# A hybrid decoder layer on eight cores: normaliser stored as rows, load stage by single tiles, small block in paired units, last tile in halves

## The edit

- `n_prompt` isn't stored per head any more. GpSimd copies column 256 of the state into `nP` [128, 8] at each head's end (`pool_nP`); in step 69 PE transposes nP to 8 rows of 128 (`pe_nP`), ScalarE copies them (`act_nP`), and SP stores the rows once, in step 70.
- In the load stage the four units of a block are computed tile by tile: `pe_part` does 128 columns of a unit, `pe_claim` at the first of four tiles, the tick at the last. Order and look-ahead of the engines' lists are changed, the small units of block 4 come ahead of tiles 2 and 3, a first Square on ScalarE loads its table, and of the weights k0, u1 and the pool weights wp are issued later, behind more x tiles.
- In step t = 9 both rows of a small block are one unit: oo, zz, qq, kk with 2 x 128 or 2 x 144 columns in one bank, evicted by one ScalarE instruction; the gate product of both rows is one VectorE instruction.
- The last output tile is squared, normalised and stored in two halves; the mean over both is put together on GpSimd.

The diff, cut:

```diff
     if t == 9:
-        return gate_pair(h + 1, 0, 4) + qk_pair("q", h + 1, 4), gate_pair(h + 1, 1, 4) + qk_pair("k", h + 1, 4)
+        return [("oo", h + 1), ("zz", h + 1)], [("qq", h + 1), ("kk", h + 1)]
...
         def dve_load(dve):
             dve_xb(dve, 0)
-            for i in range(18):
-                if i < 17:
+            dve_xnT(dve, 0)
+            dve_xb(dve, 1)
+            dve_xnT(dve, 1)
+            dve_xb(dve, 2)
+            for i in range(2, 18):
+                if 5 <= i < 17:
                     dve_xb(dve, i + 1)
                 dve_xnT(dve, i)
+                if i < 5:
+                    dve_xb(dve, i + 1)
...
+        def pe_part(pe, use, i):
+            x, row, b = use
+            r = i - 2 - 4 * b
+            c0 = TILES[i][0]
+            if r == 0:
+                w_ready(pe, x, row // 2)
+                pe_claim(pe, use)
+            wt = wslot[W_SLOT[(x, row // 2)]]
+            f0 = 128 * (row % 2)
+            for k in range(8):
+                ins = pe.matmul(out=ps[:, bank_of[use], 128 * r:128 * r + 128], lhsT=wt[:, k, f0:f0 + 128], rhs=xnT[:, k, c0:c0 + 128],
+                                start=(k == 0), stop=(k == 7))
+            if r == 3:
+                ins.then_inc(*tick(f"pe_{x}", row, b))
...
+        def pe_both(pe, use):
+            x, h = use
+            c0, n = block_cols(x[0], 4)
+            w_ready(pe, x[0], h)
+            bank = pe_claim(pe, use)
+            wt = wslot[W_SLOT[(x[0], h)]]
+            for dc in range(2):
+                for k in range(8):
+                    ins = pe.matmul(out=ps[:, bank, n * dc:n * dc + n], lhsT=wt[:, k, 128 * dc:128 * dc + 128], rhs=xnT[:, k, c0:c0 + n],
+                                    start=(k == 0), stop=(k == 7))
+            ins.then_inc(*tick(f"pe_{x}", h))
...
+        def pool_nP(pool, h):
+            pool.wait_ge(*is_free(("U", h, 16)))
+            pool.tensor_copy(out=nP[:, 2 * h:2 * h + 2], in_=C_st[h % 2][:, :, 256]).then_inc(*tick("pool_nP", h))
+        def pe_nP(pe):
+            pe_claim(pe, ("nP",))
+            pe.wait_ge(*due("pool_nP", 3))
+            pe.transpose(out=ps[0:8, 7, 0:128], in_=nP[:, :], identity=identf).then_inc(*tick("pe_nP"))
...
+        def act_last(act, half):
+            act.wait_ge(*is_free(("out", 16, half)))
+            act.wait_ge(*due("act_osq", 15 + half))
+            act.activation(out=junk[:, 512 * half:512 * half + 512], in_=xo[16 % NXO][:, 512 * half:512 * half + 512], func=AF.Square,
+                           accum_out=ssq[:, 36 + half:37 + half]).then_inc(*tick("act_osq", 16 + half))
...
         def tensor_program(pe):
             pe_gate(pe, 1)
+            pe_unit(pe, ("u", 0, 4))
+            pe_unit(pe, ("u", 1, 4))
             pe_tile(pe, 2)
-            for b in BL:
-                for i, u in enumerate(units_load(b)):
-                    pe_unit(pe, u)
-                    j = 3 + 4 * BL.index(b) + i
-                    if j < 18:
-                        pe_tile(pe, j)
-                        pe_gate(pe, j - 1)
-                    if j == 17:
-                        pe_gate(pe, 17)
+            pe_unit(pe, ("q", 0, 4))
+            pe_unit(pe, ("q", 1, 4))
+            for i in range(2, 18):
+                us = units_load((i - 2) // 4)
+                if 5 <= i < 17:
+                    pe_tile(pe, i + 1)
+                pe_gate(pe, i)
+                pe_part(pe, us[0], i)
+                if i < 5:
+                    pe_tile(pe, i + 1)
+                pe_part(pe, us[1], i)
+                pe_part(pe, us[2], i)
+                pe_part(pe, us[3], i)
...
         def scalar_program(act):
-            for j in range(6):
-                act_tile(act, j)
-            for b in BL:
-                for i, u in enumerate(units_load(b)):
-                    act_unit(act, u)
-                    j = 6 + 4 * BL.index(b) + i
-                    if j < 18:
-                        act_tile(act, j)
+            act.wait_ge(*due("dve_const", "half"))
+            act.activation(out=rst[:, 79:80], in_=mhalf[:, :], func=AF.Square)
+            act_tile(act, 0)
+            act_tile(act, 1)
+            act_unit(act, ("u", 0, 4))
+            act_unit(act, ("u", 1, 4))
+            act_tile(act, 2)
+            act_unit(act, ("q", 0, 4))
+            act_unit(act, ("q", 1, 4))
+            for i in range(3, 18):
+                act_tile(act, i)
+                if i in (7, 11, 15):
+                    for u in units_load((i - 7) // 4):
+                        act_unit(act, u)
+            for u in units_load(3):
+                act_unit(act, u)
...
         def gpsimd_program(pool):
-            later = {6: ("k", 0), 9: ("u", 1), 14: ("za", 0), 17: ("u", 2)}
+            later = {10: ("k", 0), 14: ("za", 0), 16: ("u", 1), 17: ("u", 2)}
...
-                if i == 12:
+                if i == 17:
                     pool.dma_start(out=wp, in_=wpl.rearrange("p (g i c) -> p g i c", g=4, i=2)).then_inc(*land("wp"))
...
                         if t1 == 16:
                             pool_rstd(pool, h1, SC)
+                            pool_nP(pool, h1)
...
-                        sp.dma_start(out=n_prompt[h1].rearrange("(dc p o) -> p dc o", p=128, o=1), in_=C[:, :, 256:257], **NCD
-                                     ).then_inc(*land(f"Cout{h1 % 2}", h1))
...
+                if s == 70:
+                    sp.wait_ge(*is_free(("nP",)))
+                    sp.dma_start(out=n_prompt.rearrange("h (d p) -> (h d) p", p=128), in_=sn_tok[0:8, 0:128]).then_inc(*land("smallout", "np"))
...
+            for half in range(2):
+                sp.wait_ge(*due("dve_last", half))
+                sp.dma_start(out=y_sample[:, 512 * half:512 * half + 512], in_=xo[16 % NXO][:, 512 * half:512 * half + 512]
+                             ).then_inc(*land(f"xo{16 % NXO}", "out", 16 if half else "first"))
```

More of the change, by code:

```diff
@@ L245, in gates_of, with qk_use @@
 def gates_of(units):
-    return [(u[1], u[2]) for u in units if u[0] == "z"]
+    return [(u[1], u[2]) for u in units if u[0] == "z"] + [(2 * u[1], 4) for u in units if u[0] == "zz"]
+def qk_use(x, h, b):
+    return (x + x, h) if h >= 1 and b == 4 else (x, 2 * h + 1, b)
 def gate_order():
@@ L256, in gate_order @@
         before, after = fill_of(s)
-        for g in gates_of(before + after):
-            order[g] = len(order)
+        for row, b in gates_of(before + after):
+            n = 1 + max(order.values())
+            order[(row, b)] = n
+            if b == 4:
+                order[(row + 1, b)] = n
     return order
@@ L804, in pe_unit @@
                 pe_nout(pe)
+            elif len(use) == 2:
+                pe_both(pe, use)
             else:
@@ L907, in act_unit, with dve_gate_both @@
                 act_nout(act)
+        def dve_gate_both(dve, h):
+            i = OZ[(2 * h, 4)]
+            dve.wait_ge(*is_free(("zz", h)))
+            dve.scalar_tensor_tensor(out=yT[:, 8 + 2 * h:10 + 2 * h, TP:TP + 128], in0=tho[i % 2][:, 0:256].rearrange("p (d t) -> p d t", t=128),
+                                     scalar=1.0, in1=zs[i % 2][:, 0:256].rearrange("p (d t) -> p d t", t=128),
+                                     op0=ALU.add, op1=ALU.mult).then_inc(*tick("dve_gate_y", i))
         def dve_gate_y(dve, row, b):
@@ L1483, in scalar_program @@
                     act_out(act, s - 56)
-            for j in range(15, 17):
-                act_out(act, j)
+                if s == 69:
+                    act_nP(act)
+            act_out(act, 15)
+            act_last(act, 0)
+            act_last(act, 1)
         def vector_program(dve):
@@ L1505, in vector_program @@
                         dve_S(dve, h, t)
-                for g in gates_of(before):
-                    if any(u[0] == "o" for u in before):
-                        dve_gate_y(dve, *g)
+                for u in before:
+                    if u[0] == "zz":
+                        dve_gate_both(dve, u[1])
                 if s >= 56:
@@ L1534, in vector_program @@
                         dve_H5(dve, h3, SC)
-                for g in gates_of(before):
-                    if not any(u[0] == "o" for u in before):
-                        dve_gate_y(dve, *g)
+                for u in before:
+                    if u[0] == "z":
+                        dve_gate_y(dve, u[1], u[2])
                 for g in gates_of(after):
@@ L1540, in vector_program @@
             dve_out_norm(dve, 14)
[L1541 to L1544, removed]
+            dve_out_add(dve, 15, 0)
+            dve_out_add(dve, 15, 1)
+            dve_out_norm(dve, 15)
+            dve_out_add(dve, 16, 0)
+            dve_out_add(dve, 16, 1)
+            dve_last_norm(dve, 0)
+            dve_last_norm(dve, 1)
         def gpsimd_program(pool):
@@ L1631, in gpsimd_program @@
                             pool_rstd(pool, h1, SC)
+                            pool_nP(pool, h1)
                 if s >= 56:
                     pool_out(pool, s - 56)
```

(4 more changed lines are left out.)

55 lines of the change are left out of this document (49 added, 6 removed).

## What the kernel has to compute

```python
xn = rms_norm(h, norm_w)
proj = xn @ w_in                                  # u, z_a, q, k, v, o, z_b (1024 each), i, f (4 each)
pooled, pool_rows = causal_multiscale_pool(u_a, pool_prev, pos0)      # windows 2, 4, 8, 16 on four channel groups
y_a = einsum(pooled, w_pool) * pool_scale * silu(z_a)
# mLSTM, 4 heads of 256, chunk by chunk (one chunk of 8 for the sample sequences):
num = inter * (q @ C) + s @ v;  qn = inter * (q @ n) + sum(s);  h = num / max(|qn|, exp(-m_t))
C_new = decay * C + k^T (w_end * v);  n_new = decay * n + sum(w_end * k)
y_b = layernorm(h) * mhln_w * sigmoid(o) * silu(z_b)
out = rms_norm(h + concat(y_a, y_b) @ w_out, normf_w)
```

## Baseline

| | |
|---|---|
| median of 3 runs | 756.01 us (748.45 to 758.92) |
| the profiled execution | 759.8 us; its span (core 2) 758.3 us |
| spans of cores 0 to 7 | 728.3, 727.2, 758.3, 751.3, 733.1, 730.1, 757.1, 746.5 us |
| busy on core 2 | PE 685.5 us (90%), DVE 408.4 (54%), ACT 326.4 (43%), POOL 179.0 (24%) |
| chain that ended last, core 2 | PE 73%, DMA 16%, issue 4%, DVE 3%, ACT 2% |
| stores of n_prompt | 4 of 1.0 KB, median 17.4 us from issue to landing on core 2, 12.3 on core 0 |

### One profiled run, no edit

One profiled execution on the slowest core, in us unless ns is written; L12 is line 12 of the kernel. 1 busy time (PEld: TensorE's weight loads), 2 busy tenths in 40 slices (PEclk: granted clock), 3 DMA queues, 4 the chain that ended last, 5 costly groups with the idle time before them and its releaser, 6 DMA issues.

```text
span 758.3 us, 15876 instructions; the slowest of 8 cores (727.2 to 758.3 us)
## 1 busy us (share of the span) xinstructions
PE 685.5 (90%) x4454; PEld 396.1 (52%) x4528; DVE 408.4 (54%) x933; ACT 326.4 (43%) x685; POOL 179.0 (24%) x401
## 2 busy tenths in 40 slices
PE   1899999999999899989779999897999779999994
PEld 1654454455544566655446665565666435555541
DVE  2862626355474365655535656564654337676742
ACT  2752433323332455564345665464654234343311
POOL 2530000000000223333313423332324212332210
PEclk9999999999999999999979999999999799999997
DMA  8996115051110234436944435864336965666494
GB/s 200 276 239 105 19 29 98 1 85 29 30 45 13 43 110 112 113 103 78 87 111 112 113 101 87 121 128 112 100 97 46 145 196 189 195 202 208 148 77 173
DMA packets 51892, 84.85 MB, mean 112 GB/s; under 512 B 5190, under 2 KB 40130, under 8 KB 51794
## 3 DMA queue, kind: packets, MB, share of 16 engines
q1 hardware_dynamic: 46338, 64.41, 31.2%
q0 software_dynamic: 5472, 19.42, 19.4%
HBM read 75.83 MB, written 27.85 MB: 137 GB/s over the span
## 4 chain that ended last, share of the span: by engine, by line
PE 73%; DMA 16%; issue 4%; DVE 3%; ACT 2%; SPq 1%; POOL 0%; DVEq 0%; ACTq 0%; POOLq 0%
PE ps L748 41%; PE ps L1325 13%; PE ps L1048 6%; DMA reg_a<-sC 5%; DMA yT<-xp 4%; DMA wslot<-wo 3%; DMA xnT<-xp 2%; DMA C_sample<-reg_a 2%; PE ps L768 2%; PE ps L1170 2%; PE ps L1179 2%; PE ps L1217 1%; PE ps L1222 1%; PE ps L1052 1%; PE ps L1286 1%
## 5 line engine op out<-in xcount | busy, mean ns | idle before, releaser
L748 PE MATMUL ps<-xnT,wslot 128*128 128x512 bf16 (+2 forms) x1864 | 376.3, 350 | 10.3 <-ACT reg_t L886 4.3
L748 PEld LDWEIGHTS ps<-xnT,wslot 128*128 128x128 bf16 x1920 | 171.3, 99 | 168.4 <-issue 13.6
L1325 PE MATMUL ps<-wslot,yT 128*128 128x512 bf16 x529 | 124.7, 388 | 7.3 <-DMA wslot<-wo 3.9
L1262 POOL TENSOR_TENSOR stt<-stt,mhalf 128x1 f32<-128x1 f32 x68 | 39.0, 574 | 310.3 <-DVE stt L1255 310.3
L1325 PEld LDWEIGHTS ps<-wslot,yT 128*128 128x128 bf16 x544 | 53.5, 100 | 68.3 <-issue 13.4
L1296 DVE SCALAR_TENSOR_TENSOR yT<-ps,mh,yT 128x128 bf16<-128x128 bf16 x136 | 41.5, 345 | 80.0 <-PE ps L1286 80.0
L1048 PE MATMUL ps<-wslot,xnT 128*128 128x256 bf16 (+1 forms) x464 | 60.9, 275 | 12.0 <-ACT reg_t L888 11.4
L1100 DVE SCALAR_TENSOR_TENSOR reg_a<-ps,EX,cst 128x128 bf16<-128x128 f32 x68 | 23.8, 350 | 68.3 <-PE ps L1082 64.9
L1048 PEld LDWEIGHTS ps<-wslot,xnT 128*128 128x128 bf16 (+1 forms) x464 | 44.7, 98 | 29.5 <-issue 13.8
L1136 POOL TENSOR_SCALAR reg_g<-reg_a,Wf 128x256 bf16<-128x256 bf16 x64 | 59.5, 930 | 0.0
L1209 ACT ACTIVATE reg_b<-reg_a 128x512 bf16<-128x512 f32 x64 | 40.1, 626 | 30.2 <-DMA reg_a<-sC 30.2
(11 more groups left out here) (162 smaller groups left out, 838.4 us busy)
## 6 DMA issues: line engine op xcount, KB each, us to landing
reg_a<-sC SPq DMA_DIRECT2D x64, 256.0 KB, 3.2
C_sample<-reg_a SPq DMA_DIRECT2D x64, 256.0 KB, 2.7
wslot<-wi POOLq DMA_DIRECT2D x28, 512.0 KB, 9.8
yT<-xp SPq DMA_DIRECT2D x16, 512.0 KB, 12.2
xnT<-xp SPq DMA_DIRECT2D x16, 512.0 KB, 5.4
y_prompt<-xnT SPq DMA_DIRECT2D x16, 512.0 KB, 5.8
wslot<-wo POOLq DMA_DIRECT2D x8, 512.0 KB, 21.8
C_prompt<-reg_a SPq DMA_DIRECT2D x4, 256.0 KB, 11.8
```

The lines of the kernel that those rows point to most:

```text
L748: ins = pe.matmul(out=ps[:, bank, 0:n], lhsT=wt[:, k, f0:f0 + 128], rhs=xnT[:, k, c0:c0 + n], start=(k == 0), stop=(k == 7))
L1262: pool.tensor_tensor(out=s[:, 11:12], in0=s[:, 10:11], in1=mhalf[:, :], op=ALU.pow).then_inc(*tick("pool_pow", i))
L1325: ins = pe.matmul(out=ps[:, bank, :], lhsT=yT[:, ic, c0:c0 + 128], rhs=wt[:, o0:o0 + 512], start=(ic == 0), stop=(ic == 15))
```

## Expected

Bound: a program worth about 728 us, PE busy some 90%, plus 30 us lost only on some cores. Core 2's span: 758.3 - 26.2 + 5 - 4 - 1 = 732.1; with 1.5 outside it, 733 (727 to 740).

## Measured

The edit saved 3.5% of the run time.

The changed kernel takes 728.06 us (median of four runs, 726.98 to 729.14) against 756.07 (748.45 to 758.92): a ratio of 0.9645, 95% interval 0.9573 to 0.9716, faster. The profiled execution took 726.98.

What follows compares the result with a forecast made beforehand.

Steps and rivals of the forecast that it cites:

- n stores: Element stores of n after each head, replaced by one row store: 26.2 us gone on core 2.
- the cores that never lost it: Cores next in line after core 2, taken as free of the stall; they cap the gain at 30 us.
- cover the wait: On core 0, loads of sC running four ahead were said to hide the stores' delay, so they cost little.
- engines held up by tiny writes: After head 0 on core 2, DMA engines busy at share 1.04 moved 46 GB/s, against an ordinary 82 at 0.28.
- Load stage: New tile-wise load stage ends at 73.7 against 69.1 us: 4.6 longer, taken as 5, ends -6 and +9.
- The rival of the low clock: PE stays at the lower clock through the load stage: 24 us more, 761 with late first units; chance 0.03.
- Step 9: Step 9 of heads 0 to 2, four double units for eight: saves 3.3 to 4.6 us, taken as 4.
- Last tile: Last output tile in halves, from last add to last store's issue: saves 1 us, ends 0 and 2.
- x first worth nothing: Load stage: moving x loads ahead of u1 and wp gains nothing, as tile 17 landed before its transposes anyway.
- small instructions for n free: GpSimd copies, PE transpose and ScalarE copy for n cost nothing; without cover, under 1 us each.
- the stall that stays in part: Weight loads and state transfers meeting after heads 0 to 2 cause the stall, so most stays: 750 us; chance 0.17.
- The gaining load stage: Evictions and small units cost ScalarE nothing, so the load stage ends at 63.4: 722 us; chance 0.13.

Runs made afterwards that it cites:

- the reordered kernel: Changed kernel with only ScalarE's load-stage order changed: Squares of tiles 2, 3, 8, 12 and 16 ahead of evictions; 715.74 us, ratio 0.9447.
- the first experiment: Kernel before with only n kept as rows and stored once as 8 rows of 512 bytes; 724.34 us, ratio 0.9561.

## Looking back

### Why the prediction came out as it did

The forecast was 733 and the time is 728. Followed through the runs, the 758.3 of the kernel before becomes 724.3 with n as rows, 718.4 with step 9 and the last tile as well, and 728.1 with the new load stage: -34.0, -5.9 and +9.6. The prediction had -26.2, -5 and +5. Its two large terms were too small by 7.8 and 4.6, with opposite signs; that the forecast came within 5 us is in part luck. The causes it named for the three parts are the ones that the runs show, but steps from them to a size failed.

- *n stores, taken at 26.2.* Measured 34. The failing step is "the cores that never lost it, so no more than 758.3 - 728.3 = 30 can be had". Core 0 lost 6.4 us after head 2, which stood in the earlier trace rows (39.01 for five steps) and which I never compared with steps elsewhere; I read core 2 against core 0 and so took core 0's loss for zero. On core 2 the loss after head 2 was 13.4, not 7.0. The reason given for core 0, that loads four ahead "cover the wait", misses what differs: core 2 loads as far ahead, but the transfers behind the store took over twice as long there (13.3 against 5.7 us), as its pair was held up and core 0's was spared. That it is the store was right; "engines held up by tiny writes" was too wide, as writes of 8 bytes held up no pair for long.
- *Load stage, taken at 5.* The kernel paid 9.6. On core 2, for which it was worked out, nearly exact: tile 7's transposes came at 36.3 (37.9 forecast), tile 17's at 68.9 (69.3), the end at 74.0 (73.7). But the time is set by the slowest core, and core 2 was no measure for the others. Before, it was the last to end the stage (68.9, granted clock 0.95 from 30 to 63 us; the others 66.3 to 67.6 at 1.00); after, only one core ended it earlier. "I take 5, since the gaps at the start may keep the lower rate on for longer" put the clock's cost at the start and at 0.4. It comes behind pauses in the middle: behind that of tile 16 on all cores (2.83 to 3.47 us for a tile's 32 matmuls, against 1.95), behind that of tile 12 on cores 0, 5, 6 and 7, behind that of tile 8 on cores 5 and 6. The rival of the low clock was right in kind and far too dear in size.
- *Step 9, taken at 4.* 4.1 in one pair of runs, 5.3 in the other; the third step varies from core to core.
- *Last tile, taken at 1.* 1.1 to 1.2.
- *x first worth nothing; small instructions for n free.* The first was not tried by itself. Issuing u1, u2 and wp later still gained 2.8 us in the reordered kernel, 1.2 of them (mean of the cores) from stops called issue, which the prediction did not have. Nothing speaks against the second: in the run with n alone the normalisations run on without a gap.

Of the rivals, the stall that stays in part is refuted by the first experiment. The gaining load stage is refuted for this order of instructions, though the tile-wise stage itself can gain: with Squares ahead of evictions and weights late it ends at 62.2, 5 us before the old one.

### What to carry to other kernels

A store whose rows are single 4-byte elements can cost tens of microseconds in transfers it has nothing to do with; here it was worth a copy and a transpose to make rows of it, and even runs of 8 bytes took most of the price away. A core that looks unhurt is no baseline until its own steps have been compared with each other, and a change costed on the slowest core has to be costed on the next one too. On an in-order engine, work that others wait for belongs ahead of work that itself waits for them: that order alone was worth 12 us.

### What the runs showed of the hardware

- 128 writes of 4 bytes against 128 of 8 bytes: 756.5 and 732.3 us, with 10 pairs of cores in 16 held up for long against none. The Trainium skill ("DMA: Bandwidth & Descriptors", Specifications) has a read-modify-write below 512 bytes, by which both are alike; the measurement parts them. Why is open: the size of a write and the number of elements from one partition were not tried apart.
- The price of the element stores isn't fixed: 21 of 76 pairs of cores were spared in the kernel before. One execution took 734.0 us, with all four pairs spared (cores between 725.4 and 732.5), where the runs of the table lie at 748 to 759.
- Cutting 512-column matmuls into parts of 128 has a cost off the engine's own busy time: 0.9 to 3.6 us a core of stops without a shown wait while the DMA engines were at a share of 0.91 to 0.99, and 0.1 on the mean of the cores with the loads moved.
- A pause can lower TensorE's clock on some cores and not on others: behind the wait for tile 8, of 1.8 us, the granted clock was 0.59 on core 5 (3.14 us for 32 matmuls of 128 columns) and 1.00 on core 2 (1.95), in the same execution.
